# Two raw buffers for the experts' down weights, experts walked in pairs, and another order on ScalarE

**Profiler page.** One profiled execution on the slowest core, in us unless ns is written; L12 is line 12 of the kernel. 1 busy time (PEld: TensorE's weight loads), 2 busy tenths in 40 slices (PEclk: granted clock), 3 DMA queues, 4 the chain that ended last, 5 costly groups with the idle time before them and its releaser, 6 DMA issues.

```text
span 1082.9 us, 15206 instructions
## 1 busy us (share of the span) xinstructions
PE 1031.5 (95%) x5065; PEld 837.8 (77%) x5066; DVE 682.1 (63%) x1098; ACT 517.0 (48%) x907; POOL 194.9 (18%) x336
## 2 busy tenths in 40 slices
PE   6999999999899999997999999999999999988996
PEld 5877699987667788875877888777788888866884
DVE  4422466740967765467599477999945753577764
ACT  6733322031312121256688467898845662463332
POOL 2711001100012221311001000100000000076641
PEclk9999999999999999997999999999999999998999
DMA  8994320210623362446599676999957744253531
GB/s 343 277 285 74 104 80 1 79 63 20 198 73 121 94 243 92 146 152 245 182 384 380 245 291 223 385 363 402 375 214 293 273 175 166 76 192 121 180 108 44
DMA packets 72247, 210.06 MB, mean 194 GB/s; under 512 B 10895, under 2 KB 36111, under 8 KB 59274
## 3 DMA queue, kind: packets, MB, share of 16 engines
q1 hardware_dynamic: 62090, 175.07, 45.4%
q0 software_dynamic: 6512, 21.77, 6.0%
q10 hardware_dynamic: 3600, 12.62, 2.9%
HBM read 170.79 MB, written 38.65 MB: 193 GB/s over the span
## 4 chain that ended last, share of the span: by engine, by line
PE 71%; DVE 11%; ACT 8%; issue 5%; DMA 2%; DVEq 1%; POOL 1%; ACTq 0%; another core or an unknown queue 0%; POOLq 0%; SPq 0%
PE bank L639 10%; PE bank L641 10%; PE bank L640 9%; ACT w_hi L2044 5%; PE bank L633 4%; PE bank L664 4%; PE bank L666 4%; PE bank L665 4%; PE bank L735 3%; PE bank L736 3%; PE bank L737 3%; PE bank L886 2%; PE bank L888 2%; PE bank L887 2%; DVE w_lo L1609 2%
## 5 line engine op out<-in xcount | busy, mean ns | idle before, releaser
L1609 DVE SCALAR_TENSOR_TENSOR w_lo<-raw_gu,cols,w_hi 128x512 fp32r<-128x512 f32 x256 | 173.7, 746 | 7.0 <-issue 3.1
L2044 ACT ACTIVATE w_hi<-raw_gu,cols 128x512 fp32r<-128x512 f32 x256 | 161.9, 713 | 9.6 <-issue 9.6
L639 PE MATMUL bank<-w_hi,xh 128*128 128x512 f32 x384 | 152.6, 397 | 2.0 <-DVE xl L1115 2.0
L641 PE MATMUL bank<-w_hi,xl 128*128 128x512 f32 x384 | 150.4, 392 | 0.0
L640 PE MATMUL bank<-w_lo,xh 128*128 128x512 f32 x384 | 150.2, 391 | 0.0
L639 PEld LDWEIGHTS bank<-w_hi,xh 128*128 128x128 f32 x384 | 72.6, 189 | 16.7 <-issue 2.4
L641 PEld LDWEIGHTS bank<-w_hi,xl 128*128 128x128 f32 x384 | 72.5, 189 | 15.6
L640 PEld LDWEIGHTS bank<-w_lo,xh 128*128 128x128 f32 x384 | 72.6, 189 | 14.4
L1115 DVE TENSOR_TENSOR w_lo<-raw_d,w_hi 128x1024 fp32r<-128x1024 f32 x64 | 74.1, 1220 | 12.2 <-ACT w_hi L2047 12.2
L639 PE MATMUL bank<-w_hi,hid_hi 128*128 128x512 f32 x192 | 79.0, 412 | 0.0
L1649 DVE TENSOR_TENSOR sg<-bank,sg 128x256 f32<-128x256 f32 x48 | 20.1, 419 | 92.5 <-ACT sg L2062 92.5
(11 more groups left out here) (390 smaller groups left out, 2172.8 us busy)
## 6 DMA issues: line engine op xcount, KB each, us to landing
raw_gu<-in_w_gate_up SPq DMA_DIRECT2D x64, 1024.0 KB, 6.9
raw_d<-in_w_down_rows SPq DMA_DIRECT2D x32, 1024.0 KB, 7.3
y_rows<-yb ACTq DMA_DIRECT2D x24, 512.0 KB, 5.5
raw_w<-in_w_in_blocks SPq DMA_DIRECT2D x20, 512.0 KB, 6.9
y_rows<-ones SPq DMA_DIRECT2D x16, 512.0 KB, 6.6
xr<-in_x_prompt_t SPq DMA_DIRECT2D x8, 512.0 KB, 9.4
xst<-in_x_prompt SPq DMA_DIRECT2D x8, 512.0 KB, 10.2
raw_o<-in_w_out SPq DMA_DIRECT2D x8, 512.0 KB, 3.4
```

Of the source, the lines that this page charges most:

```text
L639: nc.tensor.matmul(out, lh(k), rh(k), start=(k == 0), stop=False)
L641: last = nc.tensor.matmul(out, ll(k), rh(k), start=False, stop=(k == (K or len(ks)) - 1))
L1609: ins = V.scalar_tensor_tensor(out=gu_lo[:, k, half, :], in0=raw_gu[half][:, k, :], scalar=gain(e, k), in1=gu_hi[:, k, half, :].bitcast(F3 ...
L2044: ins = A.activation(gu_hi[:, k, half, :], raw_gu[half][:, k, :], ACT.Copy, scale=gain(e, k))
```

**Old kernel.**

- time, median of 3 runs: 1089.42 us (1087.49 to 1089.66)
- time of the profiled execution: 1084.62 us
- its span: 1082.9 us
- busy share of the span: PE 95%, DVE 63%, ACT 48%, POOL 18%
- granted TensorE clock, mean: 0.985
- mean DMA rate: 194 GB/s
- period of a block in the stretch 668 to 764 us (experts of one block): 19.17 us
- period of a block in the stretch 794 to 883 us (experts of several blocks): 17.7 to 18.0 us

**Task.**

```python
def hierarchical_moe(m, w_rg, b_rg, w_re, b_re, w_gate, w_up, w_down):
    ...
    y = jnp.zeros_like(t)
    for e in range(N_EXPERTS):
        hid = jax.nn.silu(t @ w_gate[e]) * (t @ w_up[e])
        y = y + comb[:, e:e + 1] * (hid @ w_down[e])
    return y.reshape(shp)
```

**Change tried.** There are two raw buffers for down weights, used by even and by odd experts. SyncE loads the down weights of expert e + 1 where it loaded those of expert e, and loads those of expert 1 before the loop. VectorE, ScalarE and SyncE walk the experts in pairs, so that the number of the buffer is fixed in the code; TensorE's loop stays. On ScalarE D0 and D1 both stand ahead of the block's two evictions. The restart of a semaphore at the end of a block is left out on both engines.

```diff
-        raw_d = placed("raw_d", B1, DN)[:, :].rearrange("p (k n) -> p k n", k=DC)
+        raw_d = [placed(f"raw_d{n}", at, DN)[:, :].rearrange("p (k n) -> p k n", k=DC) for n, at in enumerate((B1, 4 * D * NW))]
...
+            if pairs:
+                with eng.Fori(0, NE // 2 - 1) as pair:
+                    for parity in range(2):
+                        expert(eng.snap(2 * pair + parity), True, parity)
+                expert(NE - 2, True, 0)
+            else:
+                with eng.Fori(0, NE - 1) as e:
+                    expert(e, True, None)
+            expert(NE - 1, False, 1)
...
-                down(e, 0, sp.snap(done - DC // 2))
-                down(e, 1, done)
+                if down_too:
+                    down(sp.snap(e + 1), 1 - parity, 0, sp.snap(done - DC // 2))
+                    down(sp.snap(e + 1), 1 - parity, 1, done)
...
+            for part in range(2):
+                down(1, 1, part, None)
...
                     b_hid(dve.snap(n + 1), 0)
-                own.restart()
...
                 act.wait_ge(s("down_done"), n)
+                if more and splits:
+                    split(e + 1 if isinstance(e, int) else act.snap(e + 1), "D0", 1 - parity)
+                    split(e + 1 if isinstance(e, int) else act.snap(e + 1), "D1", 1 - parity)
                 act.wait_ge(s("y_stored"), act.snap(16 * n))
                 A.activation(yb[:, 0:BANK], bank[6][:, :], ACT.Copy).then_inc(s("bank6_free"), 1)
                 if more:
                     A.activation(yb[:, BANK:], bank[7][:, :], ACT.Copy).then_inc(s("bank7_free"), 1)
-                if more and splits:
-                    split(e + 1, "D0")
                 act.wait_ge(s("bank6_free"), act.snap(n + 1))
                 act.wait_ge(s("bank7_free"), act.snap(n + 1))
                 act.dma_start(y_rows[bass.ds(b * P, P), :], yb).then_inc(s("y_stored"), 16)
-                if more and splits:
-                    split(e + 1, "D1")
                 if more:
                     b_silu(act.snap(n + 1), 0)
...
-                own.restart()
```

More of the change, by code:

```diff
@@ L365, in blocks_in_all, with each_block, expert @@
             return eng.snap(first + eng.value_load(plan_u[0:1, 2 * NE - 1:2 * NE], min_val=1, max_val=MAXB))
-        def each_block(eng, one_block):
+        def each_block(eng, one_block, pairs):
             eng.wait_ge(s("plan_ready"), 1)
-            def expert(e, more):
+            def expert(e, more, parity):
                 first = eng.value_load(plan_u[0:1, bass.ds(e, 1)], min_val=0, max_val=BLOCKS - 1)
@@ L377, in expert @@
                     with eng.Fori(0, eng.snap(count - 1)) as j:
[L378 to L383, removed]
+                        one_block(eng.snap(first + j), e, False, True, parity)
+                one_block(eng.snap(first + count - 1), e, True, more, parity)
+            if pairs:
[7 more added lines that the diff above has]
+            expert(NE - 1, False, 1)
         block = ctx.enter_context(nc.Block())
@@ L520, in gate_up, with down @@
                              i["w_gate_up"][bass.ds(e, 1), q, part].rearrange("o p n -> p (o n)")).then_inc(s(f"w{2 * q + part}_loaded"), 16)
-            def down(e, part, done):
+            def down(e, parity, part, done):
                 if done is not None:
                     sp.wait_ge(s("w_split"), done)
-                sp.dma_start(raw_d[:, part * DC // 2:(part + 1) * DC // 2].rearrange("p k n -> p (k n)"),
-                             i["w_down_rows"][bass.ds(e, 1), part].rearrange("o p n -> p (o n)")).then_inc(s(f"d{part}_loaded"), 16)
+                sp.dma_start(raw_d[parity][:, part * DC // 2:(part + 1) * DC // 2].rearrange("p k n -> p (k n)"),
+                             i["w_down_rows"][bass.ds(e, 1), part].rearrange("o p n -> p (o n)")).then_inc(s(f"d{part}_of{parity}_loaded"), 16)
             for n in range(1, TILES + 2):
@@ L556, in _ @@
                     for part in range(2):
-                        down(0, part, None)
+                        down(0, 0, part, None)
                 if n == TILES + 1:
@@ L564, in _, with next_expert @@
             total = blocks_in_all(sp)
-            def next_expert(e):
-                done = sp.snap(STEPS * e)
+            def next_expert(e, down_too, parity):
+                done = STEPS * e if isinstance(e, int) else sp.snap(STEPS * e)
                 for q in range(2):
@@ L569, in next_expert @@
                         gate_up(e, q, part, sp.snap(done - DC - (3 - 2 * q - part) * KC // 2))
-                down(e, 0, sp.snap(done - DC // 2))
-                down(e, 1, done)
+                if down_too:
+                    down(sp.snap(e + 1), 1 - parity, 0, sp.snap(done - DC // 2))
+                    down(sp.snap(e + 1), 1 - parity, 1, done)
+            sp.wait_ge(s("m_stored"), 16 * TILES)
+            sp.wait_ge(s("out_stored"), 32)
             sp.wait_ge(s("lg_ready"), TILES)
+            for part in range(2):
+                down(1, 1, part, None)
             sp.dma_start(ps_in, i["p_sample_t"].rearrange("(k p) t -> p k t", p=P)).then_inc(s("p_loaded"), 16)
-            with sp.Fori(1, NE) as e:
-                next_expert(e)
+            with sp.Fori(0, NE // 2 - 1) as pair:
+                next_expert(sp.snap(2 * pair + 1), True, 1)
+                next_expert(sp.snap(2 * pair + 2), True, 0)
+            next_expert(NE - 1, False, 1)
             for q in range(2):
@@ L582, in _ @@
                                  i["w_pg_rows"][q, part]).then_inc(s(f"w{2 * q + part}_loaded"), 16)
-            sp.wait_ge(s("w_split"), STEPS * NE - DC // 2)
-            sp.dma_start(raw_d[:, 0:PC, :], i["w_ple"][0].rearrange("(k p) n -> p k n", p=P)).then_inc(s("d0_loaded"), 16)
+            sp.wait_ge(s("w_split"), STEPS * (NE - 1) - DC // 2)
+            sp.dma_start(raw_d[0][:, 0:PC, :], i["w_ple"][0].rearrange("(k p) n -> p k n", p=P)).then_inc(s("d0_of0_loaded"), 16)
             sp.wait_ge(s("w_split"), STEPS * NE)
@@ L1007, in b_rows, with one_block @@
                 transposes(xg, P, 4, 8, bank[1]).then_inc(s("xTp_done"), 1)
-            def one_block(b, e, splits, more):
+            def one_block(b, e, splits, more, parity):
                 n = pe.snap(b + 1)
@@ L1041, in _ @@
             pe.wait_ge(s("en_ready"), 2 * NW)
-            each_block(pe, one_block)
+            each_block(pe, one_block, False)
             FIRST = STEPS * NE
@@ L1598, in _, with split @@
             own.restart()
-            def split(e, at):
+            def split(e, at, parity):
                 done = STEPS * e if isinstance(e, int) else dve.snap(STEPS * e)
@@ L1612, in split @@
                         ks = q - 2 * KC
-                        ins = lo(d_lo[:, ks, :], raw_d[:, ks, :], d_hi[:, ks, :])
+                        ins = lo(d_lo[:, ks, :], raw_d[parity][:, ks, :], d_hi[:, ks, :])
                     ins.then_inc(s("w_split"), 1)
@@ L1624, in final_ple @@
                 dve.wait_ge(s("w_high"), STEPS * NE + KC // 2 + k + 1)
-                lo(wple_lo[:, k, :], raw_d[:, k, :], wple_hi[:, k, :]).then_inc(s("w_split"), 1)
+                lo(wple_lo[:, k, :], raw_d[0][:, k, :], wple_hi[:, k, :]).then_inc(s("w_split"), 1)
             def final_pg(half, k):
@@ L1663, in one_block @@
                 elif splits:
-                    split(e + 1, "A0")
+                    split(e + 1 if isinstance(e, int) else dve.snap(e + 1), "A0", 1 - parity)
                 b_hidT(0, dve.snap(2 * n))
                 if more and splits:
-                    split(e + 1, "A1")
+                    split(e + 1 if isinstance(e, int) else dve.snap(e + 1), "A1", 1 - parity)
                 b_hid(n, 1)
@@ L1671, in one_block @@
                 if more and splits:
-                    split(e + 1, "B")
+                    split(e + 1 if isinstance(e, int) else dve.snap(e + 1), "B", 1 - parity)
                 elif not more:
@@ L1682, in one_block @@
                 if more and splits:
-                    split(e + 1, "D0")
-                    split(e + 1, "D1")
+                    split(e + 1 if isinstance(e, int) else dve.snap(e + 1), "D0", 1 - parity)
+                    split(e + 1 if isinstance(e, int) else dve.snap(e + 1), "D1", 1 - parity)
                 if more:
                     b_hid(dve.snap(n + 1), 0)
-                own.restart()
             dve.sem_inc(s("bank7_free"), 1)
@@ L1691, in _ @@
                 dve.sem_inc(s(name), 1)
-            split(0, "A0")
+            split(0, "A0", 0)
             dve.wait_ge(s("ple_done"), 2 * NW)
-            split(0, "A1")
+            split(0, "A1", 0)
             b_xT(1)
             for part in ("B", "D0", "D1"):
-                split(0, part)
+                split(0, part, 0)
             b_hid(1, 0)
             own.restart()
-            each_block(dve, one_block)
+            each_block(dve, one_block, True)
             def c_en(m):
@@ L2029, in _, with split @@
```

(27 more changed lines are left out.)

**Outcome.** The edit cost 1.3% of the run time.

The changed kernel takes 1100.02 us (median of 4 runs, 1095.94 to 1106.2) against 1088.45 us of the kernel before in the same comparison. The ratio of the two kernels' times is 1.0128 with a 95% interval of 1.0092 to 1.0165. So the change is slower, by 11.6 us between the medians and by about 14 us by the ratio.

The account below looks back on a forecast made before the run. The prediction took a loop over three engines, not one engine, to bound the one-block experts. Later SiLU against idle and loop savings summed to 0 to +0.5 us a cycle, about +2 us: 1091 us, range 1083 to 1096.5.

Parts of the forecast that it names:

- the sum: Forecast total over nine cycles of the one-block experts: 0 to +0.5 us a cycle, about +2 us in all.
- a loop over three engines sets the pace: One-block experts: blocks follow every 19.17 us though TensorE needs about 17.7; at most 13 us to win in nine cycles.
- the second raw buffer brings nothing to it: Second buffer and earlier load take nothing off the one-block experts' path: no wait of these cycles ends with a transfer.
- VectorE's 0.81 us of idle goes: Before VectorE's down low parts: 0.81 us of idle vanishes as ScalarE's down high parts start 0.96 us earlier.
- it then waits for the SiLU: After its down low parts, VectorE was expected to wait for ScalarE's SiLU, which comes about 0.6 us later.
- the SiLU comes about 0.6 us later: On ScalarE, eviction wait (0.24 us) and store issue (0.37) become exposed, delaying SiLU and next gate high part about 0.6 us.
- the loss of a period: Net change per cycle of the one-block experts, claimed as 0 to +0.5 us, about +2 us in all.
- a slack: VectorE's first low part, following the next gate high part, was given some 0.6 us of slack at most.
- the earlier load of expert 1's down weights costs nothing: Load ahead of the expert loop: claimed only to take nothing off the cycles' path; no cost was counted.
- fewer loop jumps and no semaphore restarts win 0.1 to 0.2 us a period: At loop ends: half the jumps and the semaphore restarts go, about 0.1 to 0.2 us a cycle.
- The strongest way to the other side: If the SiLU was not binding, VectorE's 0.81 us is won in each of nine cycles: 1082 us; no separate chance given.
- the ring: The loop of three engines waiting for each other, claimed to set the 19.17 us between one-block experts.

**Why the prediction was right on the direction and wrong on the size.**

The main cause is the new order on ScalarE: with the down high parts ahead of the evictions, the SiLU and the register loads for the next expert follow directly on the store. With the old order put back and all else of the change kept, the time went from 1.0128 to 1.0035 of the kernel before, and the loop over the experts (from the first block's transposes behind gate and up to the last block's) from 432.85 to 419.43 us. With the new order alone in the kernel before, the time was 1.0133.

The direction was no firm forecast: slower had a chance of 0.40, and the sum gave 2 us where the medians lie 11.6 us apart.

- **That a loop over three engines sets the pace, and that the second raw buffer brings nothing to it,** was right. In the traces before and after, no engine's wait in the loop ended with a weight transfer. With the old order, and the early load of expert 1's down weights held back behind the first gather, the two buffers and the pairs gave 1.0008 (0.9982 to 1.0035).
- **That VectorE's 0.81 us of idle goes, and that it then waits for the SiLU,** was right. In one expert of the changed kernel VectorE now waits 0.18 us for the SiLU and then stands idle for 2.09 us ahead of the next expert's first low part, most of it in its own two register loads (0.61 and 0.77 us).
- **That the SiLU comes about 0.6 us later, because the wait for the evictions and the store's issue are no longer hidden under a down high part,** was right: 0.69 us of idle stand before it.
- **The term that was mis-sized is the loss of a period, put at 0 to +0.5 us and +2 us in all.** It took the 1.06 us between the SiLU and the next gate high part as fixed and set the later SiLU against a slack. The runs showed 1.3 us a period: with the new order alone, the two stretches that hold the nine periods grew by 12.0 us, of which the other blocks gave 1.0 us back. The 1.06 us grew to between 1.21 and 2.83 us, since the two register loads at the head of an expert now follow directly on the store; nothing in the sum stood for that. The second of these loads took 0.27 to 0.31 us on ScalarE and VectorE before, and after the change up to 1.61 us on ScalarE and up to 1.33 us on VectorE. With the store cut to an eighth of its bytes and the order kept, it took 0.28 to 0.32 us again, and 6.4 of 13.4 us came back. The other 7 us stay with the order. By the timeline they go with the SiLU and the register loads standing behind the evictions' wait and the store's issue (nine waits of 0.69 us are 6.2 us); no run shows this share by itself. With the SiLU alone moved ahead of that wait the loop won 0.4 us, for the wait then stood before the next high part.
- **That the earlier load of expert 1's down weights costs nothing** was argued for the periods alone. Ahead of the first block it delays the first gather of token rows: issued 0.5 us before the gather, it made TensorE wait 7.7 us for it instead of 3.5, and 3.2 us when the load was held back until the gather had landed. The kernels with and without the early load are not told apart by their times (1.0128 and 1.0131; with the old order 1.0035 and 1.0008, with intervals that overlap), so these 3 to 4 us are shown by the traces only.
- **That fewer loop jumps and no semaphore restarts win 0.1 to 0.2 us a period** rested on no row and was somewhat low: with the old order they, with the second buffer, won 2.7 us in nine periods, 0.3 us each. Two kinds of period take turns there, 18.7 us and 19.1 us, where all took 19.1 to 19.2 us before; by the order of the code the short ones are those whose expert is reached without a jump back in the loop. Behind the new order less of the win is seen: the loop took 432.85 us with pairs (431.71 us with the early load held back) and 433.12 us without.

The strongest way to the other side, 0.81 us won in each period, did not come about: taking VectorE's idle away only moved the wait to the next step of the ring.

**What to carry to other kernels.**

When work is reordered on an engine, look at what the moved instruction had been hiding. A store's wait and issue cost ScalarE nothing while a 1 us copy ran over them, and 0.69 us a period when nothing did. Where several engines wait for each other in a ring, idle time taken from one of them is no gain until the whole ring is shorter; count the ring, not the engine. Keep register loads at the head of a loop some 3 us away from the issue of a large store. Keep early prefetches behind a transfer that someone already waits for; here this was worth 3 to 4 us in the traces, and the times didn't resolve it.

**What the runs showed of the hardware.**

A register load from SBUF whose median was 0.28 us on ScalarE and 0.30 us on VectorE (line 375) took as much as 1.61 us behind a 512 KB store from SBUF that had just been issued, on the engine that issued it and, up to 1.33 us, on one that didn't; a load of line 374 took up to 1.68 us on VectorE. The Trainium skill, "DMA: Bandwidth & Descriptors", in "Latency and other measured facts", gives `tensor_load` a floor of about 600 ns. The traces here show 273 to 316 ns for all 48 such instructions (TENSOR_LOAD) of line 375 in the kernel before, on three engines, and the measurement decides.

The slowing was seen in the first 3 us of the store alone. In the changed kernel the nine loads that began 0.1 or 0.2 us after the end of the store's issue took 0.28 to 0.34 us. Of those that began 0.5 to 2.7 us after it most were slowed; one begun 0.8 us after it took 1.61 us. In the kernel before, the loads began 2.9 us or more after the end of the issue, while the store (a median of 7.8 us from issue to landing between 700 and 745 us) was mostly still under way, and took 0.27 to 0.39 us. What it is in the store's first microseconds that holds the loads up was not tried.

The Trainium skill, "Runtime: NRT & Kernel Launch", in "Instruction fetch mechanics", says that a taken branch to code outside the fetched window stalls until the code is there. By that rule the longer loop over pairs could have been the slow part. The traces don't bear it out here: with pairs and the old order the time from SiLU to the next high part was 0.79 to 1.12 us, and 1.03 to 1.10 us in the kernel before, without pairs.
